# A hybrid mixer layer: PSUM pairs in turning roles, u and gb in their own head's period, half of the output weights loaded early

**Profiler page.** How to read it: one execution, slowest core, us unless ns; L and a number is a source line. 1 busy time by engine, 2 the same in 40 slices (tenths; PEclk the granted TensorE clock), 3 DMA queues, 4 the chain that set the end, 5 groups by cost and what they waited for, 6 DMA issues and landing times.

```text
span 717.5 us, 7493 instructions; the slowest of 8 cores (711.8 to 717.5 us)
## 1 busy us (share of the span) xinstructions
PE 510.9 (71%) x2498; PEld 244.1 (34%) x2498; DVE 472.6 (66%) x449; ACT 380.5 (53%) x380; POOL 72.1 (10%) x108
## 2 busy tenths in 40 slices
PE   1133999999767767767767767767768109999994
PEld 1122555544333333333333333333333003444441
DVE  1114799744239948958957957957957995277554
ACT  2214756326478478478488487587587840022111
POOL 3002322210000000000000000000000000011000
PEclk9999999999889989989988988988988757999998
DMA  8999943033213213213222322321100993066422
GB/s 171 181 206 254 213 94 30 0 28 32 22 16 30 22 16 29 23 15 28 24 44 22 31 44 19 34 45 15 16 29 3 157 231 108 1 217 223 166 102 115
DMA packets 54150, 54.83 MB, mean 76 GB/s; under 512 B 40032, under 2 KB 40032, under 8 KB 54112
## 3 DMA queue, kind: packets, MB, share of 16 engines
q0 software_dynamic: 43888, 22.29, 26.8%
q1 hardware_dynamic: 10224, 32.06, 13.0%
HBM read 66.14 MB, written 10.49 MB: 107 GB/s over the span
## 4 chain that ended last, share of the span: by engine, by line
PE 62%; DVE 12%; ACT 8%; issue 8%; DMA 7%; another core or an unknown queue 2%; DVEq 0%; POOL 0%; SPq 0%; ACTq 0%; POOLq 0%
PE ps L727 22%; PE ps L769 16%; PE ps L717 10%; PE ps L707 7%; DVE xc L470 7%; DMA adaW<-ada_w 6%; PE ps L759 5%; ACT tr L351 2%; ACT xc L307 2%; PE ps L782 2%; DMA ti<-yspill 2%; DVE xcb L477 1%; ACT L323 1%; ACT gub L323 1%
## 5 line engine op out<-in xcount | busy, mean ns | idle before, releaser
L727 PE MATMUL ps<-xmT,wr 128*128 128x512 bf16 x768 | 189.3, 405 | 29.8 <-ACT gub L323 28.4
L470 DVE SCALAR_TENSOR_TENSOR xc<-ps,par,xc 128x770 f32<-128x770 f32 x72 | 72.7, 1019 | 89.5 <-ACT xc L307 84.1
L727 PEld LDWEIGHTS ps<-xmT,wr 128*128 128x128 bf16 x768 | 78.5, 103 | 137.1 <-issue 60.4
L717 PE MATMUL ps<-xmT,wr 128*128 128x388 bf16 x384 | 80.2, 374 | 45.2 <-DVE xc L470 45.2
L769 PE MATMUL ps<-xmT,V 128*128 128x512 bf16 x256 | 62.2, 387 | 30.2 <-DMA ti<-yspill 30.0
L759 PE MATMUL ps<-xcb,wg 128*128 128x512 bf16 (+1 forms) x160 | 46.3, 399 | 36.6 <-DVE xcb L477 21.1
L717 PEld LDWEIGHTS ps<-xmT,wr 128*128 128x128 bf16 x384 | 41.5, 109 | 83.3 <-issue 63.2
L225 POOL DMA_DIRECT2D wr<-w_in x32 | 28.2, 881 | 326.0 <-PE ps L727 220.7
L351 ACT ACTIVATE ti<-ps,der 128x1024 f32<-128x1024 f32 (+1 forms) x48 | 41.2, 899 | 36.6 <-PE ps L759 36.3
L707 PE MATMUL ps<-W,xmT 128*128 128x512 bf16 x256 | 57.8, 384 | 1.1 <-DVE Bt L577 0.7
L351 ACT ACTIVATE tr<-ps,der 128x1024 f32<-128x1024 f32 (+1 forms) x48 | 40.7, 907 | 13.6 <-PE ps L759 13.5
(11 more groups left out here) (94 smaller groups left out, 674.9 us busy)
## 6 DMA issues: line engine op xcount, KB each, us to landing
xin<-x SPq DMA_DIRECT2D x16, 512.0 KB, 11.3
wr<-w_in POOLq DMA_DIRECT2D x32, 256.0 KB, 5.5
out<-tr SPq DMA_DIRECT2D x16, 512.0 KB, 2.9
adaW<-ada_w POOLq DMA_DIRECT2D x3, 2048.0 KB, 34.1
xmT<-w_out POOLq DMA_DIRECT2D x2, 2048.0 KB, 26.0
gub<-x SPq DMA_DIRECT2D x8, 512.0 KB, 4.0
a<-x SPq DMA_DIRECT2D x8, 512.0 KB, 4.3
W<-w_in POOLq DMA_DIRECT2D x1, 2048.0 KB, 60.8
```

Of the source, the lines that this page charges most:

```text
L470: e.scalar_tensor_tensor(out=xcp, in0=src[:, :, tp:tp + 385], scalar=par[:, P_CW + h * 4 + tp:P_CW + h * 4 + tp + 1], in1=xcp, op0=ALU.mul ...
L717: m = e.matmul(pslice(c + b * 512, 388), lhsT=wr[:, k * 128:(k + 1) * 128], rhs=xmT[:, k * XP + o:k * XP + o + 388], start=(k == 0), stop= ...
L727: m = e.matmul(pslice(c + b * 512, 512), lhsT=wr[:, slot * 1024 + k * 128:slot * 1024 + (k + 1) * 128], rhs=xmT[:, k * XP + o:k * XP + o + ...
```

**Old kernel.**

| what | before |
|---|---|
| time, median of 3 | 719.03 us (718.96 to 719.38) |
| profiled execution | 719.03 us, span of its slowest core 717.5 us |
| spans of the 8 cores | 711.8 to 717.5 us |
| TensorE busy | 510.9 us (71%) |
| VectorE busy | 472.6 us (66%) |
| ScalarE busy | 380.5 us (53%) |
| DMA engines, HBM | 66.14 MB read, 10.49 MB written |

**Task.**

```python
sh_x, sc_x, g_x = ada_mod(c, ada_w, ada_b)
xa, ga, u, v, gb = split_proj((rmsnorm(x, norm_g) * (1 + sc_x) + sh_x) @ w_in)
xc = short_conv(xa)                                # 4 taps, context in front
r, i = sigmoid(xc @ wa + ba), sigmoid(xc @ wx + bx)  # per head of 128, per direction
a = exp(-8 * r * softplus(-lam))
h = scan(a, sqrt(1 - a * a) * (i * xc))            # forwards and backwards, summed
y_lru = (hf + hb) * silu(ga)
y_sgu = gelu(u) * (w_s @ layernorm(gelu(v)) + b_s) * silu(gb)
out = rmsnorm(x + g_x * (concat(y_lru, y_sgu) @ w_out), final_g)
```

**Modification.** The four PSUM pairs change roles from head to head, given by (h + j) % 4; the gates take two of them, u and then the mix the other two, gb and xa follow in the gates' pairs. u of a head is projected between its own gates, in halves; gb comes behind the gates; then the mix, the next xa and both halves of the next ga. ScalarE does both halves of u and of gb behind the gates, then all four Exp, then taps and roots in turn. VectorE takes the whole recurrence of the head before ahead of this head's gating products. The second buffer for Silu(gb) is gone, Y of all heads uses two buffers and six of them are spilled, the gate of the residual (gx) goes to DRAM and comes back. The half of w_out that belongs to the gating unit is loaded during head 1 into the space of the v weights; the other half and the spilled Y are loaded when the last gb is projected. The first four row groups of the output start with the products of the gating unit.

```diff
-    yspill_d = nc.dram_tensor("yspill", [4, 128, T], BF16).ap()
+    yspill_d = nc.dram_tensor("yspill", [6, 128, T], BF16).ap()
+    gx_d = nc.dram_tensor("gx_sc", [128, D], F32).ap()
...
-        gxb = W16[:, 0:2048].bitcast(F32)
-        sps = [sp[:], W16[:, 2048:4096].bitcast(F32)]
+        gxt = gub[:, D:2 * D]
         fgb = wr[:, 0:2048].bitcast(F32)
-        wob = xmT[:, 0:16 * 1024]
+        gxb = wr[:, 2048:4096].bitcast(F32)
+        wobs = [xmT[:, 0:8192], W16[:, 0:8192]]
...
-        Yh = [W16[:, 4096:6144], W16[:, 6144:8192]] + [ystg[:, (h % 2) * T:(h % 2 + 1) * T] for h in range(2, 8)]
-        yre = [ti0[:, 0:2048].bitcast(BF16), ti1[:, 0:2048].bitcast(BF16)]
-        Yfin = [Yh[0], Yh[1], yre[0][:, 0:T], yre[0][:, T:2 * T], yre[1][:, 0:T], yre[1][:, T:2 * T], Yh[6], Yh[7]]
+        Yh = [ystg[:, (h % 2) * T:(h % 2 + 1) * T] for h in range(8)]
+        Yfin = [xmT[:, 8192 + h * T:8192 + (h + 1) * T] for h in range(5)] + [ti0[:, 0:1024].bitcast(BF16), Yh[6], Yh[7]]
...
+        def role(h, j):
+            return (h + j) % 4
+        fill += [(0, ("t", 0, 0)), (1, ("t", 0, 0)), (role(0, 0), ("ga", 0, 0)), (role(0, 1), ("ga", 0, 1))]
         for h in range(8):
-            forder += [("ga", h, 0), ("ga", h, 1), ("mix", h, 0), ("mix", h, 1)]
+            fill += [(role(h, 0), ("u", h, 0)), (role(h, 1), ("u", h, 1))]
+            fill += [(role(h, 2 + j % 2), ("g", h, j)) for j in range(12)]
+            fill += [(role(h, 2), ("gb", h, 0)), (role(h, 3), ("gb", h, 1)), (role(h, 0), ("mix", h, 0)), (role(h, 1), ("mix", h, 1))]
             if h < 7:
-                forder += [("u", h + 1, 0), ("u", h + 1, 1), ("gb", h + 1, 0), ("gb", h + 1, 1),
-                           ("xa", h + 1, 0), ("xa", h + 1, 1), ("xa", h + 1, 2)]
-        fpos = {x: f for f, x in enumerate(forder)}
+                fill += [(role(h, 2), ("xa", h + 1, 0)), (role(h, 3), ("xa", h + 1, 1)), (role(h, 0), ("xa", h + 1, 2)),
+                         (role(h, 1), ("ga", h + 1, 0)), (role(h, 2), ("ga", h + 1, 1))]
...
+            e.wait_ge(v_gx, 1)
+            e.dma_start(out=gx_d[:, :], in_=gxt).then_inc(d_gxs, 16)
+            for h in range(6):
                 e.wait_ge(v_y, h + 1)
-                e.dma_start(out=yspill_d[h - 2], in_=Yh[h]).then_inc(d_sp[h % 2], 16)
-            e.wait_ge(d_sp[0], 32)
-            e.wait_ge(d_sp[1], 32)
-            e.wait_ge(p_ga, 16)
+                e.dma_start(out=yspill_d[h], in_=Yh[h]).then_inc(d_sp[h % 2], 16)
+            e.wait_ge(d_gxs, 16)
+            e.wait_ge(d_sp[0], 48)
+            e.wait_ge(d_sp[1], 48)
+            e.wait_ge(p_gb, 16)
             e.dma_start(out=fgb, in_=fgrep_d[:, :]).then_inc(d_fg, 16)
+            e.dma_start(out=gxb, in_=gx_d[:, :]).then_inc(d_gxl, 16)
+            for h in range(5):
+                e.dma_start(out=Yfin[h], in_=yspill_d[h]).then_inc(d_yr, 16)
             e.wait_ge(v_y, 7)
-            for i in range(4):
-                e.dma_start(out=Yfin[2 + i], in_=yspill_d[i]).then_inc(d_yr, 16)
+            e.dma_start(out=Yfin[5], in_=yspill_d[5]).then_inc(d_yr, 16)
...
+                if h == 1:
+                    e.dma_start(out=k3(wobs[1], 1024), in_=woutv[:, 8:16, :]).then_inc(d_wob[1], 16)
+            e.wait_ge(p_gb, 16)
+            e.dma_start(out=k3(wobs[0], 1024), in_=woutv[:, 0:8, :]).then_inc(d_wob[0], 16)
...
-            if h >= 1:
-                e.wait_ge(v_gg, 2 * h - 1 + i)
-            e.activation(out=sps[i], in_=pslice(fpair("gb", h, i), 1024), func=AF.Silu).then_inc(a_gb)
+            else:
+                e.wait_ge(v_gg, 2 * h + i)
+            e.activation(out=sp[:], in_=pslice(fpair("gb", h, i), 1024), func=AF.Silu).then_inc(a_gb)
...
-                if h < 7:
-                    act_u(e, h + 1, 0)
-                    act_u(e, h + 1, 1)
-                    act_gb(e, h + 1, 0)
-                    act_gb(e, h + 1, 1)
-                act_a(e, h, 0)
-                act_a2(e, h, 0)
+                act_u(e, h, 0)
+                act_u(e, h, 1)
+                act_gb(e, h, 0)
+                act_gb(e, h, 1)
+                for d in range(2):
+                    act_a(e, h, d)
+                    act_a2(e, h, d)
                 if h < 7:
                     act_tap(e, h + 1, 0)
-                act_a(e, h, 1)
+                act_root(e, h, 0)
                 if h < 7:
                     act_tap(e, h + 1, 1)
-                act_a2(e, h, 1)
+                act_root(e, h, 1)
                 if h < 7:
                     act_tap(e, h + 1, 2)
...
                 if h >= 1:
                     dve_u(e, s - 2)
                     dve_u(e, s - 1)
+                    dve_scan(e, s - 2)
+                    dve_scan(e, s - 1)
+                    dve_sum(e, h - 1)
+                    dve_y(e, h - 1)
...
                 dve_gg(e, h, 0)
                 dve_gg(e, h, 1)
                 dve_mix(e, h, 0)
                 dve_fin(e, h, 0)
                 dve_mix(e, h, 1)
                 dve_fin(e, h, 1)
-                if h >= 1:
-                    dve_scan(e, s - 2)
-                    dve_scan(e, s - 1)
-                    dve_sum(e, h - 1)
                 dve_w(e, s)
                 dve_w(e, s + 1)
-                if h >= 1:
-                    dve_y(e, h - 1)
...
+        def pe_half(e, kind, h, i, b, slot, landed):
+            if b == 0:
+                pe_free(e, kind, h, i)
+                e.wait_ge(landed, 16 * (h + 1))
+            c = fpair(kind, h, i)
+            o = X0 + i * 1024 + b * 512
+            for k in range(8):
+                m = e.matmul(pslice(c + b * 512, 512), lhsT=wr[:, slot * 1024 + k * 128:slot * 1024 + (k + 1) * 128],
+                             rhs=xmT[:, k * XP + o:k * XP + o + 512], start=(k == 0), stop=(k == 7))
+            return m
...
+                pe_gate(e, h, 0)
+                pe_gate(e, h, 1)
+                pe_half(e, "u", h, 0, 0, 1, d_ru)
+                pe_gate(e, h, 2)
+                pe_half(e, "u", h, 0, 1, 1, d_ru).then_inc(p_u)
+                pe_gate(e, h, 3)
+                pe_gate(e, h, 4)
+                pe_half(e, "u", h, 1, 0, 1, d_ru)
+                pe_gate(e, h, 5)
+                pe_gate(e, h, 6)
+                pe_half(e, "u", h, 1, 1, 1, d_ru).then_inc(p_u)
+                for j in range(7, 12):
+                    pe_gate(e, h, j)
+                pe_gb(e, h, 0)
+                pe_gb(e, h, 1)
                 pe_mix(e, h, 0)
...
                 pe_mix(e, h, 1)
...
                 if h < 7:
                     pe_xa(e, h + 1, 0)
                     pe_xa(e, h + 1, 1)
                     pe_xa(e, h + 1, 2)
                     pe_ga(e, h + 1, 0)
-            early = [8, 9, 10, 11, 12, 13, 14, 15, 0, 1, 2, 3, 4, 5, 6]
-            e.wait_ge(v_fin, 16)
+                    pe_ga(e, h + 1, 1)
+            sgu = [8, 9, 10, 11, 12, 13, 14, 15]
+            lru = [0, 1, 2, 3, 4, 5, 6, 7]
             e.wait_ge(d_wob[1], 16)
-            e.wait_ge(a_gate, 96)
+            e.wait_ge(v_fin, 14)
+            for tg in range(2):
+                e.wait_ge(a_gb, 15 + tg)
+                pe_out(e, tg, sgu[:7], True, False)
+            for tg in range(2, 4):
+                e.wait_ge(v_fin, 13 + tg)
+                if tg == 2:
+                    pe_out(e, tg, sgu[:7], True, False)
+                else:
+                    pe_out(e, tg, sgu, True, False)
+            for tg in range(3):
+                pe_out(e, tg, sgu[7:], False, False)
             e.wait_ge(d_wob[0], 16)
-            e.wait_ge(d_yr, 64)
+            e.wait_ge(d_yr, 96)
             e.wait_ge(v_y, 7)
-            for tg in (2, 3, 0, 1):
-                pe_out(e, tg, early, True, False)
+            for tg in range(4):
+                pe_out(e, tg, lru[:7], False, False)
             e.wait_ge(v_y, 8)
             for tg in range(4):
-                pe_out(e, tg, [7], False, True).then_inc(p_o)
+                pe_out(e, tg, lru[7:], False, True).then_inc(p_o)
             for tg in range(4, 16):
                 e.wait_ge(v_og, tg - 3)
-                pe_out(e, tg, early + [7], True, True).then_inc(p_o)
+                pe_out(e, tg, sgu + lru, True, True).then_inc(p_o)
```

**Effect.** Run time went down by 4.7%.

The changed kernel takes 684.5 us (median of four runs; the three that are compared took 683.8 to 685.1) against 719.0 us. The ratio is 0.953, interval 0.950 to 0.955, so 34.5 us are gained. The profiled execution took 684.0 us, with a span of 682.4 us on its slowest core.

A forecast was written before the change was run, and what follows sets the result against it. The prediction took VectorE to bound the heads, with 41.5 us of work plus 7 us of waits per head. From 719 us it took 42 for the heads, 10 for the start and 10 for the tail: 657 us, range 644 to 676.

The forecast's parts named there:

- The start: Ahead of head 0: only 32 of 80 projection matmuls stay, saving 10 of 17.43 us.
- The heads: Middle of the kernel: VectorE becomes the limit, period 48.5 us instead of 54.6, saving 42 us over seven heads.
- the taps around the roots: In each head: VectorE waits 2.07 us each, 4.14 for two, within 7 us of estimated waits.
- the single sp buffer: In each head: the hand-over through this buffer costs VectorE about 2 us, within 7 us of estimated waits.
- The way to the slower side: In the heads: TensorE at half speed throughout gates and u, period past 58 us, about 725 us; slower: chance 0.04.
- The tail: Behind head 7's gates: first output group ends after 63 to 65 us instead of 74.5, 10 us saved.

**Why the prediction was too fast, and what the time hangs on.**

**The outcome.** The kernel gained 34.5 us (719.0 to 684.5) where 62 were forecast (657, range 644 to 676). It gained mainly because a chain that ran through two heads was cut. Before, VectorE waited 10.6 us per head for ScalarE's first tap of the next convolution, since the next head's u, gb and xa came one after another behind this head's gates. With u and gb moved into their own head, that wait is 2.2 us. A new one of 5.1 us came up ahead of the gating product. VectorE's idle time per head fell by 3.3 us and the period by 3.1, from 54.6 to 51.4 (over four heads); from the gates of head 0 to those of head 7 it is 20.9 us less. Another 13 us come from the start, where head 0's u and gb no longer stand ahead of its gates. This reading of the gain rests on the waits before and after; no run put u and gb back alone.

**The start was foreseen.** 10 us were forecast from 48 of 80 matmuls less; 13.0 were measured. The 32 that are left took 6.91 us of the 17.43, so 10.5 by themselves; they also began 2.4 us earlier, at 147.45 in place of 149.88 us.

**The heads were the step that failed.** The forecast said that VectorE becomes the limit, with 41.5 us of work and 7 of waits, 48.5 in all. VectorE worked 42.4 us (42.2 before, over the same four heads) and waited 9.1. The waits that I counted were too long: the taps around the roots cost 2.2 us per head where I had put down 4 to 5, and the single sp buffer 1.3 where I had put down 2 (1.8 us more are short gaps between instructions). The one that I left out was 3.8 us ahead of the first gating product, because Silu(gb) was not ready when VectorE had finished the recurrence. From the start of the cast it takes VectorE 21.5 us to get there (461.62 to 483.16), but 25.2 (to 486.81) until ScalarE has been through twelve gate pieces, u and the first half of gb. What sets the period is that chain, and not the amount of VectorE's work: cast, VectorE's product for the head before (the first gate waits for it), the gates, gb on TensorE, Silu, and then the gating product, mix, roots and taps up to the next cast. Followed from cast to cast (461.6 to 512.8 us), the chain puts 17.4 of 51.2 us on VectorE, 10.8 on ScalarE and 11.1 on TensorE; the rest is put on no engine's work. Off the chain is what VectorE does between that product and the gating product. Two runs show it from both sides. With 2.06 us less work for VectorE in that stretch of each head (the sum of the two directions cut to 64 columns), the time stayed at 684.8 us and the wait grew from 3.65 to 5.72 us. With about 2.4 us more for ScalarE among the gates of each head (two Tanh done twice), the time rose to 711 us, 3.5 us per head.

**Shortening TensorE's part of that chain did not pay.** In most later heads of the changed kernel gb takes 8.75 us for 32 matmuls, of which the first 16 run largely at half speed (granted clock 0.81 in gb, 1.00 from the cast to gb, in the head whose gb begins at 427.69 us); the engine has waited three times for about a microsecond just before. The Trainium skill, page "TensorE: Matmul & The Clock Gate", section "What's actually happening", says that the throttled state is the default and that activity releases it. The traces agree in part: with the last five gate pieces multiplied twice the same 32 matmuls took 7.07 us, but one head of the changed kernel took 7.07 us as well, behind the same waits. The kernel with the doubled pieces took 682.2 us, with a ratio of 0.951 to the kernel before where the changed kernel has 0.953, no clear difference, because the first u of the head then ran at half speed, 3.15 in place of 1.89 us, and the doubled pieces cost 0.9. With half of u moved ahead of the gates the time was 686 us: the first gate still waited for VectorE's product, 3.9 us behind the start of the cast as before, heads of 49 us with a fast gb alternated with heads of 52 to 53 us with a slow one, and the start lost about 4 us.

**The way to the slower side.** The half-speed clock throughout gates and u, forecast as the way to 725 us, did not come: in four of the seven heads behind head 0 the four halves of u took 1.89 us each, and in the other three the first half took 2.5 to 3.6. In the last three heads the clock fell behind u, in gb.

**The tail was mis-sized.** 10 us were forecast from half of w_out being in place; 1.2 were measured. I had the first output group 63 to 65 us behind head 7's gates, limited by the last scans and the other loads; it came after 73.3 (587.87 - 514.54). The last scans were not what held it: Y of head 7 was ready at 575.2 us, 60.6 behind those gates. But the late half of w_out was asked for only when the last gb had been projected, at 539.4 us (before it was asked for at 555.9, 7.5 us behind head 7's gates, now 24.8), and took 32.8 us beside five spilled heads of Y, 2.5 MB, that come back in the same stretch. With those 2.5 MB not read back it took 23.9 us and the kernel 674.8. The Trainium skill, page "DMA: Bandwidth & Descriptors", section "Issuing engines are not separate DMA queues", says that loads issued from different engines run on the same 16 DMA engines; these two numbers agree. With Y read back, but the early half of w_out loaded late like the other, the kernel took 695.2 us. So the early load is worth about 12 us in this order, yet only 1.2 were gained. That the later request and the six spilled heads took the rest is what the rows suggest; only the five heads read back have a run of their own, 8.5 us.

**The sum.** Forecast -10, -42, -10, which gives 657. Measured -13, -21, -1, which gives 684. The heads fell short by 21 us and the tail by 9; the start gave 3 more.

**Still open.** Why the period is 51.2 us and not less. The last heads come out at 51.2 us from cast to cast on all eight cores, in the changed kernel and in the one with doubled gate pieces, though gb differs by 1.7 us between them. That the clock's stretches fit themselves to the period is what the rows look like; no run here held the clock fixed. Nor did a run bring forward VectorE's product that the first gate waits for.

**What to carry to other kernels.**

When the order of work changes so that one engine should become the limit, walk the new chain to that engine's next input as well, with every hand-over, and compare the two arrival times: here 21.5 us on VectorE stood against 25.2 us through ScalarE and TensorE. To find which of two paths sets a period, take work from one and add work to the other; each answer takes one run. Before calling a small difference between two stretches a gain, look at the same stretch on the other cores: here six heads differ by 3 us from core to core. For a load brought forward, ask what else has to land before the same instruction, and what shares the DMA engines with it: here half of the weights lay ready, and the other half still held the first output group back.

**What the runs showed that I had not expected.**

Where TensorE's waits were filled with work, the half-speed stretch moved to another place in the head instead of going, and the unedited heads do the same: one with u slow and gb fast took 51.3 us, the next, with u fast and gb slow, 51.2. Work added on ScalarE cost half as much again as its own length (3.5 for 2.4 us), while more of TensorE's matmuls ran at half speed.

Loads of half of w_out (2 MB as written) behind the last gb took 32.8 us beside 2.5 MB of reloads and 23.9 us without them.
